# No products of constants in two expert stages, one block's logits later, one weight load earlier

## The diff under test

It takes every call of `keep_busy` out of the routing and the expert loop of both layers (2, 1 and 3 products in layer 0; 4, 1 and 1 in layer 1). In layer 0 it moves the logits of block 0 from behind those of block 1 to behind the transposes of block 2. In layer 1 it issues the load of the resident expert's down matrix before the loads of expert 1.

```diff
                 for kind in ("gate", "up"):
                     load(EXTRA, kind)
+                if l == 1:
+                    load(EXTRA, "down")
                 for kind in expert_order[l, 1]:
                     load(1, kind)
                 if l == 0:
                     sp.wait_ge(*nth("mix0_mixed", 3))
-                load(EXTRA, "down")
+                    load(EXTRA, "down")
...
                     transposes(f"mix{l}", blocks, f"mix{l}_normed", only=i)
-                    if blocks[i] >= 1:
-                        if blocks[i] == 1:
-                            keep_busy(2 if l == 0 else 4)
-                            pe.wait_ge(*nth(f"mix{l}_var", nb))
+                    if blocks[i] == 1:
+                        pe.wait_ge(*nth(f"mix{l}_var", nb))
+                        pe.wait_ge(*nth(f"mix{l}_hT", 2 * i + 2))
+                        logits(i)
+                    if blocks[i] == 2:
+                        if l == 0:
+                            logits(0)
                         pe.wait_ge(*nth(f"mix{l}_hT", 2 * i + 2))
                         mm = logits(i)
-                    if blocks[i] == 1:
-                        if l == 0:
-                            logits(0)
-                        keep_busy(0 if l == 0 else 1)
                 mm.then_inc(S(f"logits{l}"), 1)
...
-                keep_busy(1)
                 pe.wait_ge(*nth(f"choice{l}", 1))
...
-                    if l == 0 and e == NE - 1:
-                        pe.wait_ge(*nth(f"y_ready{l}", e - 1))
-                        keep_busy(3)
```

## The program it belongs to

```python
glog = xf @ w_group + b_group
g = argmax(glog)                                # one of 4 groups
elog_g = (xf @ w_expert + b_expert)[group g]
vals, loc = top_k(elog_g, 2)
gates = softmax(glog)[g] * softmax(vals)
# every token's row goes to its two experts
hb = silu(xb @ w_gate[e]) * (xb @ w_up[e])
y += gate * (hb @ w_down[e])
```

## The kernel as it stood

| | |
|---|---|
| median of 3 runs | 1805.41 us |
| the profiled execution's own time | 1803.31 us |
| its span | 1801.6 us |
| TensorE busy | 84% of the span |
| VectorE busy | 52% |
| mean granted clock of TensorE | 0.937 |
| transfer engines, mean | 300 GB/s |

### Profiler output for the unedited kernel

One profiled execution on the slowest core, in us unless ns is written; L12 is line 12 of the kernel. 1 busy time (PEld: TensorE's weight loads), 2 busy tenths in 40 slices (PEclk: granted clock), 3 DMA queues, 4 the chain that ended last, 5 costly groups with the idle time before them and its releaser, 6 DMA issues. The chain is left out here.

```text
span 1801.6 us, 40689 instructions
## 1 busy us (share of the span) xinstructions
PE 1516.7 (84%) x18605; PEld 1117.7 (62%) x18605; DVE 931.0 (52%) x1905; ACT 166.5 (9%) x388; POOL 112.1 (6%) x121
## 2 busy tenths in 40 slices
PE   8999977778767899886666566689999999999998
PEld 6756645555545795664444444479699445779843
DVE  5845334543234684434322212388977563886756
ACT  2310010000000101000100000021100003400000
POOL 2000100000000440000000000060000001000000
PEclk9998978988999899998888988899999999999999
DMA  9378999999999958999999999935553434435420
GB/s 331 134 299 341 422 374 426 426 424 427 426 424 410 376 189 329 407 424 427 426 425 426 426 425 426 412 113 223 187 188 145 165 109 166 141 129 192 150 91 23
DMA packets 80505, 540.84 MB, mean 300 GB/s; under 512 B 7406, under 2 KB 9518, under 8 KB 54220
## 3 DMA queue, kind: packets, MB, share of 16 engines
q1 hardware_dynamic: 78444, 531.24, 73.4%
q0 software_dynamic: 1888, 6.95, 1.0%
HBM read 531.89 MB, written 6.29 MB: 299 GB/s over the span
## 5 line engine op out<-in xcount | busy, mean ns | idle before, releaser
L941 PE MATMUL ps<-ring,work 128*32 128x128 f32 x7936 | 307.5, 319 | 205.9 <-issue 104.3
L941 PEld LDWEIGHTS ps<-ring,work 128*32 128x32 f32 x7936 | 268.7, 129 | 248.8 <-issue 124.4
L2085 DVE TENSOR_TENSOR rowb<-rowb,ps 128x128 f32<-128x128 f32 x64 | 18.4, 288 | 337.0 <-ACT rowb L1768 337.0
L909 PE MATMUL ps<-ring,work 128*128 128x512 f32 x312 | 139.5, 592 | 0.0
L953 PE MATMUL ps<-ring,multi 128*32 128x256 f32 x1920 | 118.6, 386 | 17.2 <-DMA ring<-in_moe_w_down 16.0
L909 PEld LDWEIGHTS ps<-ring,work 128*128 128x128 f32 x312 | 59.0, 190 | 72.7 <-issue 72.7
L953 PEld LDWEIGHTS ps<-ring,multi 128*32 128x32 f32 x1920 | 63.8, 111 | 62.8 <-issue 29.2
L1468 PE MATMUL ps<-hT,ring 128*128 128x128 f32 x768 | 95.4, 275 | 1.5 <-ACT hT L1683 1.5
L909 PE MATMUL ps<-work 128*128 128x512 f32 x212 | 96.0, 592 | 0.0
L974 PE MATMUL ps<-hres,rowb 128*32 128x256 f32 (+1 forms) x1280 | 90.2, 398 | 2.9 <-DVE rowb L2052 1.5
L1468 PEld LDWEIGHTS ps<-hT,ring 128*128 128x128 f32 x768 | 90.4, 192 | 1.9 <-ACT hT L1683 1.9
(11 more groups left out here) (609 smaller groups left out, 2214.2 us busy)
## 6 DMA issues: line engine op xcount, KB each, us to landing
ring<-in_moe_w_gate SPq DMA_DIRECT2D x62, 2048.0 KB, 26.6
ring<-in_moe_w_up SPq DMA_DIRECT2D x62, 2048.0 KB, 26.6
ring<-in_moe_w_down SPq DMA_DIRECT2D x58, 2048.0 KB, 27.2
ring<-in_w_ff SPq DMA_DIRECT2D x32, 2048.0 KB, 8.0
ring<-in_sc_w_in SPq DMA_DIRECT2D x6, 2048.0 KB, 28.8
ring<-in_ssm_w_glu SPq DMA_DIRECT2D x4, 2048.0 KB, 19.7
ring<-in_lru_w_in SPq DMA_DIRECT2D x3, 2048.0 KB, 14.1
ring<-in_lru_w_out SPq DMA_DIRECT2D x2, 2048.0 KB, 23.5
```

The source lines that it names most:

```text
L909: mm = pe.matmul(ps[:, product_bank[n][i], :], left[:, k, :], right[:, k, :], start=(j == 0 and k == 0), stop=(j == pieces - 1 and k == 1))
L941: mm = pe.matmul(ps[32 * q:32 * q + 32, bank, P * u:P * u + P], x[:, k, :], gu[:, k, u, P * q:P * q + P], start=(k == 0), stop=(k == DC - 1))
L2085: link(V.tensor_tensor(hid[b], silu[b], ps[:, 4 + b, P:2 * P], ALU.mult))
```

## Forecast, written ahead of the run

The weight stream was taken to bound both expert stages, plus each stage's head. Terms 3.3 + 1.2 - 0.5 = 4 us slower gave 1809.0 us, range 1801.5 to 1815.5; faster 0.13, same 0.50, slower 0.37.

## Measured

The kernel needs nearly the same time, 0.27% more.

| | before | after |
|---|---|---|
| median of the runs compared | 1805.88 us | 1809.27 us |
| ratio to before, 95% interval | | 1.0027 (1.0017 to 1.0036) |
| the profiled execution's own time | 1803.31 us | 1807.88 us |
| its span | 1801.6 us | 1806.1 us |
| TensorE, VectorE busy | 84%, 52% | 84%, 52% |

The kernel became slower: by 3.4 us by the two medians, by about 4.9 us by the ratio (0.0027 of 1805.88), which is the figure that has an interval (3.1 to 6.5 us). The bytes moved are the same (540.84 MB). One product of constants behind layer 1's experts lies outside the two places of the change and stays.

A forecast was written before the change was run, and what follows sets the result against it.

The forecast's parts named there:

- The weight stream sets the pace: Both expert stages: transfer engines are full (420 us in layer 1), so a later first expert delays everything behind one for one.
- Layer 1's head loses its clock, 3.3 us: Layer 1's head: clock falls sooner without the products, 1.65 us for the last logits and as much again for work around them.
- Taking the products away frees almost nothing: Both layers' heads: the removed products lie in time TensorE waits anyway; at most 0.3 us gained per head, 0.5 in the sum.
- the earlier load of the resident expert's down matrix counts nothing: Layer 1's head: it fills idle transfer time near 700 us, but the next issue still waits for the first expert; nothing counted.
- Layer 0's end loses 1.2 us: Layer 0's last expert: up half took 1.96 us behind three removed products, against 3.20 us at lower clock; about 1.2 us lost.
- Layer 0's head is already slow and stays so: Layer 0's head: last logits already took 3.63 us at the lower clock, so no change was counted there.
- the way to a faster kernel: Layer 0's head: clock fall put off or ended sooner, last logits at 1.98 us, kernel ending near 1800 us; faster given 0.13.

## Afterwards

### Why the prediction was right in its sum, and where its steps failed

The kernel became 4.9 us slower by the ratio (1.0027, 1.0017 to 1.0036), 3.4 us by the medians, because the products taken out had been doing two jobs. The main cause is layer 1's head: without its six products TensorE's clock fell to its lower level ahead of the second block's logits, and the head, from expert 1's last load to the first load that an expert releases, took 20.36 us instead of 16.82. The second is layer 1's end: with a shorter program TensorE's stop behind a jump there grew from 3.44 to 5.09 us, with a fall of the clock behind it, 3.71 us in all in the two traces. Layer 0 gave nearly nothing back in them: its head took 2.52 us less, the experts behind it 2.08 us more.

- *The weight stream sets the pace, and a later first expert delays everything behind it one for one.* Right in layer 1. From the released load to the last weighted sum the eight traces (the kernels before and after, and six kernels with parts of the change) lie within 434.62 to 435.22 us, whether the head ahead of it took 16.78 or 20.36 us. In layer 0 the same stretch varied from 444.55 to 447.44 us, so there it isn't shown.
- *Layer 1's head loses its clock, 3.3 us.* Right, measured 3.54 us in the two traces: 1.64 us more for the second logits, 0.88 for the transposes ahead of them, 0.35 for the picked rows, the rest for shorter pieces. (The prediction has these logits behind six products; it is five, the sixth comes behind them.) With only those six products taken out of the kernel before, the head took 20.02 us, the second logits 3.63 us instead of 1.98, and the kernel was slower (1.0019, 1.0004 to 1.0035). Between two kernels that differ in these six products and in six more at a place where TensorE waits for weights, so that both have a program of about the old length, the heads were 20.36 and 16.78 us and the medians 1808.16 and 1805.21 us: 2.95 us (by the means 3.50, with a standard error of 1.1 from the twelve times of each).
- *Taking the products away frees almost nothing (0.5 us in the sum), and the earlier load of the resident expert's down matrix counts nothing.* Right. Layer 0's head without its three products, and with the meta block's logits later, took 23.15 us, against 23.12 with the old order and products; the last logits ran at the lower clock in both. With the down load alone moved the ratio was 0.9996 (0.9980 to 1.0011): the transfer engines worked earlier and then stood idle (a share of 0.28 in the 5 us around the released load), because that load still waits for expert 0's gate product.
- *Layer 0's end loses 1.2 us, since the last expert's up half (the products with its up matrix) runs at the lower clock without the three products.* Wrong in its cause. The up half did go from 1.96 to 3.41 us, but with the three products in place it took 3.37, 3.31 and 2.83 us in three other traces, and without them 1.95 us in one. The clock's level there differs from trace to trace with or without them; the one trace of the kernel before had a good one, and the prediction took that for the products' work.
- *Layer 0's head is already slow and stays so.* Wrong. It took 20.60 us after, 23.12 before; with the new order the heads were 20.60, 20.60, 21.53, 21.54 and 23.15 us, with the old one 23.11 to 23.13 in three traces. In the one that stayed long the last logits took 3.63 us, in the two shortest 2.25 and 2.18: the new order's gain depends on the clock, too. The prediction had named this as the way to a faster kernel. With this head alone changed the kernel was not faster (1.0018, 0.9999 to 1.0037), so how much of the gain reaches the end is open.
- *A term was missing: layer 1's end.* With six, six and twelve products fewer in the program the stop was 5.01, 5.37 and 5.09 us; with none or three fewer 3.52 and 3.38 (3.44 before). With twelve put in elsewhere in layer 0's loop, over 600 us earlier, it was 3.86 us while layer 1's head stayed at 20.36 us; with layer 1's six put back and six elsewhere it was 3.30 us. Each of these is one trace. In all eight one block of instructions (0.02 MB) is moved by q8, an instruction queue, within the stop, and TensorE goes on 2.3 to 2.8 us later (read in steps of a quarter of a microsecond). A second, smaller block on another instruction queue, q14, keeps no such distance (0 to 2.6 us). The row of q8, in a quarter of a microsecond, at 1162.50 us of the kernel before and then at 1165.25 us of the kernel after (packets, MB, share of 16 engines):

```profile
q8 instruction: 1, 0.02, 26.7%
```

```profile
q8 instruction: 1, 0.02, 26.9%
```

TensorE's last products of the expert stage end at 1161.84 and 1162.76 us, so the block comes 0.7 to 0.9 us behind that end in one and 2.5 to 2.7 us in the other. In the five traces with the short stop it is 0.5 to 1.5 us, in the three with the long one 2.4 to 3.0 us. The Trainium skill's page "Runtime: NRT & Kernel Launch", section "Instruction fetch mechanics", says that a taken jump whose target is not in the part of the program held on the chip must have it fetched by DMA first; the trace agrees in that a block is loaded and the engine resumes behind it. That it is fetched for the jump, and why a shorter program makes it come later, no run here shows. Of the 3.71 us, 1.56 are the stop, as far as the work behind it starts later; the rest is the clock, 1.79 of it in the first products of the next block (3.80 us, not 2.01). Those took 3.80 us in all three traces with the long stop and in one of the five with the short one, so the clock's part is not fixed by the stop.

So the sum was near the mark in part by luck. Its main term, layer 1's head, was right in cause and size. The 1.2 us at layer 0's end was not the products' work as far as the traces tell; layer 0's shorter head and the 3.71 us at layer 1's end were not in it, and these happened to offset each other. By the traces' terms alone the kernel with layer 1's products gone should have been about 6.8 us slower (3.2 and 3.6); its interval ends at 6.3 us (0.0035 of 1806). So not every execution need have had both in full, which single traces can't tell. What is shown is that the changed kernel came back to the time of before (1.0002, 0.9987 to 1.0017) once layer 1's six products were in place again and six more elsewhere had brought the program to its old length; in its trace head and stop were 16.78 and 3.30 us.

### What to carry to other kernels

Where a stage is bound by its weight stream, look at the last load ahead of it and the first load that the stage itself releases: in layer 1 here what lay between them was paid in full, and moving a load within that gap only moved the idle time. Products that compute nothing are no waste if they fill TensorE's waits in that gap, and it takes more than one trace to tell where they hold the clock (layer 1's head, each time) from where the clock differs from trace to trace (layer 0's end). When instructions are added to or taken out of an engine's program, look also at the jumps far behind them.

### What the runs showed of the hardware

The stop at a jump came in two sizes: 3.3 to 3.9 us in the five traces with the program at its old length or three products shorter, 5.0 to 5.4 us in the three with six or twelve fewer. The transfer engines were full (a share of 0.96 to 1.01 from 1160 to 1170 us in all eight). The clock fell to its lower level without a long pause of TensorE: in layer 1's head after the change it was busy 1.11, 0.89 and 1.47 us of the three stretches of 2 us from 706 to 712 us, its longest idle stretch there was 2.00 us, and the granted clock went from 0.99 to 0.50 right behind them.
